# One-hots of all token columns at once in the routing of a mixture-of-experts layer

**Trace summary.** The page is one execution under the profiler, slowest core; times in us unless marked ns, Lnnn a source line. Parts: engine busy times, 40 slices in busy tenths (PEclk is TensorE's granted clock), DMA queues, the critical chain, the costliest instruction groups (busy, mean ns, idle before and its releaser), DMA issues. The chain is left out here.

```text
span 2999.6 us, 43864 instructions
## 1 busy us (share of the span) xinstructions
PE 2700.4 (90%) x14305; PEld 2140.3 (71%) x14306; DVE 1633.8 (54%) x3086; ACT 1033.6 (34%) x1888; POOL 431.5 (14%) x367
## 2 busy tenths in 40 slices
PE   6899999996999999999997999399999999999950
PEld 2688888885777779998996888367666666676630
DVE  2633345415888876666664555765544654532507
ACT  3422211114666654444444443022222222222224
POOL 0022211100000000000000000023332433332410
PEclk9899999998999999999998999599999999999985
DMA  6244455535334223323212443377866777864648
GB/s 230 62 135 134 141 181 176 180 104 147 105 91 111 78 66 85 90 82 83 87 42 70 141 140 122 121 297 267 329 244 247 306 280 296 304 222 161 207 177 360
DMA packets 135786, 502.41 MB, mean 167 GB/s; under 512 B 18868, under 2 KB 43524, under 8 KB 122064
## 3 DMA queue, kind: packets, MB, share of 16 engines
q1 hardware_dynamic: 101912, 386.56, 38.0%
q0 software_dynamic: 25680, 98.79, 9.4%
q10 hardware_dynamic: 8040, 15.10, 1.8%
HBM read 391.76 MB, written 100.24 MB: 164 GB/s over the span
## 5 line engine op out<-in xcount | busy, mean ns | idle before, releaser
L441 PE MATMUL prj_acc<-h,prj_w_hi 128*128 128x512 f32 x1600 | 499.1, 393 | 7.3 <-DVE prj_w_lo L666 7.2
L441 PEld LDWEIGHTS prj_acc<-h,prj_w_hi 128*128 128x128 f32 x1600 | 299.5, 188 | 69.4 <-DVE prj_w_lo L666 7.6
L1779 PE MATMUL ex_yp<-ex_w_down_raw,ex_hidT 128*128 128x512 f32 x752 | 338.1, 592 | 1.3 <-ACT ex_hidT L1834 1.3
L1874 DVE CAST ex_w_gate_hi<-ex_w_gate_raw 128x2048 fp32r<-128x2048 f32 x64 | 82.3, 1285 | 437.4 <-PE ex_gp L1750 337.2
L441 PE MATMUL prj_acc<-h,prj_w_lo 128*128 128x512 f32 x800 | 312.4, 390 | 0.0
L1001 PEld LDWEIGHTS fox_value<-unit_v,fox_probT 128*128 128x128 f32 x2176 | 270.8, 192 | 16.2 <-ACT fox_probT L1031 6.1
L1001 PE MATMUL fox_value<-unit_v,fox_probT 128*128 128x64 f32 x2176 | 275.7, 270 | 3.0 <-ACT fox_probT L1031 2.6
L1779 PEld LDWEIGHTS ex_yp<-ex_w_down_raw,ex_hidT 128*128 128x128 f32 x752 | 139.1, 190 | 140.4 <-issue 136.8
L1021 ACT ACTIVATE fox_prob<-fox_prob,fox_low 128x128 f32<-128x128 f32 (+15 forms) x128 | 153.6, 1200 | 114.5 <-DVE fox_low L1066 114.1
L441 PEld LDWEIGHTS prj_acc<-h,prj_w_lo 128*128 128x128 f32 x800 | 150.4, 188 | 32.3
L1066 DVE CUSTOM_DVE_ANT_0 fox_prob<-fox_score,unit_negf,fox_low 128x512 f32<-128x512 f32 (+3 forms) x192 | 124.9, 650 | 88.2 <-PE fox_score L968 52.0
(11 more groups left out here) (292 smaller groups left out, 5212.4 us busy)
## 6 DMA issues: line engine op xcount, KB each, us to landing
ex_w_gate_raw<-in_w_gate SPq DMA_DIRECT2D x32, 2048.0 KB, 9.8
ex_w_up_raw<-in_w_up SPq DMA_DIRECT2D x32, 2048.0 KB, 11.1
ex_w_down_raw<-in_w_down SPq DMA_DIRECT2D x32, 2048.0 KB, 10.0
w_raw<-in_w_in POOLq DMA_DIRECT2D x24, 512.0 KB, 5.3
unit_q_hi<-q_hi_d SPq DMA_DIRECT2D x32, 384.0 KB, 4.9
unit_q_lo<-q_lo_d SPq DMA_DIRECT2D x32, 384.0 KB, 5.1
mod_xs<-in_w_ada SPq DMA_DIRECT2D x8, 1024.0 KB, 7.0
prj_swapped<-prj_raw ACTq DMA_DIRECT2D x128, 64.0 KB, 2.0
```

The costliest lines, as they stand in the source:

```text
L441: mm = pe.matmul(bank, a_[:, k, :], b_(k, c), start=(k == 0 and a_ is w_hi[w] and b_ is h_hi), stop=(k == KT - 1 and a_ is w_lo[w]))
L1779: mm = pe.matmul(yp[half][:, :], hidT[:, k, :], t.raw["w_down"][:, at], start=(k == 0), stop=(k == FT - 1))
L1874: dve.tensor_copy(w_hi[name][:, at], t.raw[name][:, at]).then_inc(s_hi[name], 1)
```

**Starting point.**

| what | before |
|---|---|
| time, median of 3 runs (lowest to highest) | 2998.81 us (2997.58 to 3000.96) |
| the profiled execution: its time / its span | 3001.46 us / 2999.6 us |
| TensorE matmul, busy | 2700.4 us (90%) |
| VectorE, busy | 1633.8 us (54%) |
| ScalarE, busy | 1033.6 us (34%) |
| GpSimd, busy | 431.5 us (14%) |
| granted TensorE clock, mean of the span | 0.952 |

**Computes.**

```python
g_idx = jnp.argmax(g_logits, axis=-1)
e_sel = jnp.take_along_axis(e_logits, g_idx[:, None, None], axis=1)[:, 0]
top_v, top_i = lax.top_k(e_sel, 2)
expert_ids = g_idx[:, None] * 8 + top_i
order = jnp.argsort(expert_ids.reshape(M))            # M = 4096 pairs of token and expert
counts = jnp.bincount(flat_e, length=32)
padded = ((counts + 127) // 128) * 128                # blocks of 128 rows, one expert each
pend = jnp.cumsum(padded)
dest = pend[e] - padded[e] + (rank of the pair in its expert)
buf = jnp.zeros((P, D)).at[dest].set(xt[tok_sorted])  # rows gathered by block
block_e = searchsorted(pend, jnp.arange(n_blocks) * 128, side='right')
out = silu(xb @ w_gate[e]) * (xb @ w_up[e]) @ w_down[e]   # for each block
```

**Change tried.**

`iota[:, :, 0:TABLE]` and the like are views with a stride of zero. The block owners come from a product of a comparison on 32 partitions with a matrix of ones; the masks by group are one instruction over four axes; the one-hots of all 32 pairs are made in bf16 in whole-array instructions (the place one-hots in four parts of eight), and the token number is carried as two numbers, q + 1 and the partition, each in its own 66 columns of the table, put together at the end.

```diff
@@ -1470,22 +1470,27 @@
         cnt = tile("cnt", E)
         cnti, nbi = tile("cnti", E, dt=I32), tile("nbi", E, dt=I32)
         nb, ones = tile("nb", E), tile("ones_e", E)
-        ended = tile("ended", TABLE, E, dt=BF16)
-        owner = tile("owner", TABLE)
+        own_end = p.sb("own_end", [E, E])
+        end_col = p.sb("end_col", [E, 1])
+        ended = p.sb("ended", [E, TABLE], BF16)
         cum = tile("cum", E + 1)
         dest = tile("dest", 2, TB)
         desti, pi, bi = (tile(n, 2, TB, dt=I32) for n in ("desti", "pi", "bi"))
         pf, bf = tile("pf", 2, TB), tile("bf", 2, TB)
-        vals = tile("vals", 2, TB)
         tab, second, unused = (tile(n, TABLE) for n in ("tab", "second", "unused"))
-        at_p = [tile(f"at_p{i}", P) for i in range(2)]
-        at_b = [tile(f"at_b{i}", TABLE) for i in range(2)]
+        Q, QB = 2 * TB, 8
+        order = tile("order", Q, dt=BF16)
+        at_p = tile("at_p", Q, P, dt=BF16)
+        at_b = tile("at_b", Q, TABLE, dt=BF16)
+        val = tile("val", Q, 2, TABLE, dt=BF16)
+        both_vals = tile("both_vals", 2, TABLE)
         prefix = p.ps("prefix", [P, TB * E])
         totals = p.ps("totals", [P, TB * E])
-        table = p.ps("table", [P, TABLE])
+        table = p.ps("table", [P, 2, TABLE])
+        owner = p.ps("owner", [P, TABLE])
         s_v, s_a, s_cnt, s_at, s_tab = (p.sem(n) for n in
                                         ("r_dve", "r_exp", "r_counted", "r_onehots", "r_table"))
-        READY_G, READY_E, READY_B = [0], [0], [0]
+        READY_G, READY_E, READY_B, READY_O = [0], [0], [0], [0]
 
         with nc.Block() as block:
 
@@ -1518,18 +1523,17 @@
                 first_max(gl, gmax, geq, goh, gdesc, G)
                 L(dve.tensor_tensor(gexp[:, :, :], gl, wide(gmax, G), ALU.subtract))
                 READY_G[0] = st.n
-                for g in range(G):
-                    L(dve.tensor_tensor(emask[:, :, g, :], el[:, :, g, :], goh[:, :, g:g + 1].to_broadcast([P, TB, E8]), ALU.mult))
+                by_group = goh[:, :, :].unsqueeze(3).to_broadcast([P, TB, G, E8])
+                L(dve.tensor_tensor(emask[:, :, :, :], el, by_group, ALU.mult))
                 L(dve.tensor_reduce(esel[:, :, :], emask[:, :, :, :].rearrange("p t g e -> p t e g"), X, ALU.add))
                 first_max(esel[:, :, :], m1, eeq, oh1, edesc, E8)
                 L(dve.scalar_tensor_tensor(out=esel2[:, :, :], in0=oh1[:, :, :], scalar=-BIG, in1=esel[:, :, :], op0=ALU.mult, op1=ALU.add))
                 first_max(esel2[:, :, :], m2, eeq, oh2, edesc, E8)
                 L(dve.tensor_tensor(gap[:, :], m2[:, :], m1[:, :], ALU.subtract))
                 READY_E[0] = st.n
-                for g in range(G):
-                    gb = goh[:, :, g:g + 1].to_broadcast([P, TB, E8])
-                    L(dve.tensor_tensor(E1[:, :, g * E8:(g + 1) * E8], oh1[:, :, :], gb, ALU.mult))
-                    L(dve.tensor_tensor(E2[:, :, g * E8:(g + 1) * E8], oh2[:, :, :], gb, ALU.mult))
+                for chosen, oh in ((E1, oh1), (E2, oh2)):
+                    L(dve.tensor_tensor(chosen[:, :, :].rearrange("p t (g e) -> p t g e", g=G),
+                                        oh[:, :, :].unsqueeze(2).to_broadcast([P, TB, G, E8]), by_group, ALU.mult))
                 L(dve.tensor_tensor(both[:, :, :], E1[:, :, :], E2[:, :, :], ALU.add))
                 READY_B[0] = st.n
 
@@ -1559,13 +1563,10 @@
                 L(dve.tensor_copy(t.cum_blocks[:, 0:E + 1], cum[:, :]))
                 L(dve.tensor_scalar(t.cum_blocks[:, E + 1:E + 2], cum[:, E:E + 1], -1.0, None, ALU.add))
 
-                L(dve.tensor_tensor(ended[:, :, :], cum[:, 1:E + 1].unsqueeze(1).to_broadcast([P, TABLE, E]),
-                                    t.consts[:, C_IOTA:C_IOTA + TABLE].unsqueeze(2).to_broadcast([P, TABLE, E]), ALU.is_le))
-                L(dve.tensor_reduce(owner[:, :], ended[:, :, :], X, ALU.add))
-
-                for c in range(CHUNKS):
-                    L(dve.tensor_scalar(t.ready[:, c, :], owner[:, :], float(CHUNKS), float(c + 1), ALU.mult, ALU.add))
-                L(dve.tensor_scalar(t.ready[:, CHUNKS, :], owner[:, :], 16.0, 16.0, ALU.mult, ALU.add))
+                L(dve.tensor_tensor(own_end[:, :], cum[0:E, 1:E + 1], t.ident[0:E, 0:E], ALU.mult))
+                L(dve.tensor_reduce(end_col[:, :], own_end[:, :], X, ALU.add))
+                L(dve.tensor_scalar(ended[:, :], t.consts[0:E, C_IOTA:C_IOTA + TABLE], end_col[:, :], None, ALU.is_ge))
+                READY_O[0] = st.n
 
                 L(dve.tensor_scalar(cum[:, :], cum[:, :], float(P), None, ALU.mult))
                 L(dve.tensor_tensor(rank[:, :, :], rank[:, :, :], cum[:, 0:E].unsqueeze(1).to_broadcast([P, TB, E]), ALU.add))
@@ -1578,19 +1579,27 @@
                 L(dve.tensor_copy(pf[:, :, :], pi[:, :, :]))
                 L(dve.tensor_copy(bf[:, :, :], bi[:, :, :]))
 
-                L(dve.tensor_scalar(vals[:, 0, :], t.consts[:, C_TOKEN:C_TOKEN + TB], 1.0, None, ALU.add))
-                L(dve.tensor_scalar(vals[:, 1, :], t.consts[:, C_TOKEN:C_TOKEN + TB], 1.0 + S, None, ALU.add))
-                for q in range(2 * TB):
-                    n, i = divmod(q, TB)
-                    if q >= 2:
-                        dve.wait_ge(s_tab, q - 1)
-                    dve.tensor_scalar(at_p[q % 2][:, :], t.consts[:, C_IOTA:C_IOTA + P], pf[:, n, i:i + 1], None,
-                                      ALU.is_equal).then_inc(s_at, 1)
-                    dve.tensor_scalar(at_b[q % 2][:, :], t.consts[:, C_IOTA:C_IOTA + TABLE], bf[:, n, i:i + 1],
-                                      vals[:, n, i:i + 1], ALU.is_equal, ALU.mult).then_inc(s_at, 1)
-                dve.wait_ge(s_tab, 2 * TB)
-
-                L(dve.tensor_copy(tab[:, :], table[:, :]))
+                iota = t.consts[:, C_IOTA:C_IOTA + P].unsqueeze(1)
+                flat = [x[:, :, :].rearrange("p n t -> p (n t)") for x in (pf, bf)]
+                L(dve.tensor_scalar(order[:, :], t.consts[:, C_IOTA:C_IOTA + Q], 1.0, None, ALU.add))
+                L(dve.tensor_tensor(at_b[:, :, :], iota[:, :, 0:TABLE].to_broadcast([P, Q, TABLE]),
+                                    flat[1].unsqueeze(2).to_broadcast([P, Q, TABLE]), ALU.is_equal))
+                L(dve.tensor_tensor(val[:, :, 0, :], at_b[:, :, :], order[:, :].unsqueeze(2).to_broadcast([P, Q, TABLE]), ALU.mult))
+                L(dve.tensor_scalar(val[:, :, 1, :], at_b[:, :, :], t.consts[:, C_TOKEN:C_TOKEN + 1], None, ALU.mult))
+                for q in range(0, Q, QB):
+                    dve.tensor_tensor(at_p[:, q:q + QB, :], iota.to_broadcast([P, QB, P]),
+                                      flat[0][:, q:q + QB].unsqueeze(2).to_broadcast([P, QB, P]), ALU.is_equal).then_inc(s_at, 1)
+
+                dve.wait_ge(s_cnt, 3)
+                for c in range(CHUNKS):
+                    L(dve.tensor_scalar(t.ready[:, c, :], owner[:, :], float(CHUNKS), float(c + 1), ALU.mult, ALU.add))
+                L(dve.tensor_scalar(t.ready[:, CHUNKS, :], owner[:, :], 16.0, 16.0, ALU.mult, ALU.add))
+                dve.wait_ge(s_tab, Q)
+
+                L(dve.tensor_copy(both_vals[:, :, :], table[:, :, :]))
+                L(dve.scalar_tensor_tensor(out=tab[:, :], in0=both_vals[:, 0, :], scalar=float(P), in1=both_vals[:, 1, :],
+                                           op0=ALU.mult, op1=ALU.add))
+                L(dve.tensor_scalar(tab[:, :], tab[:, :], float(1 - P), 0.0, ALU.add, ALU.max))
...
@@ -1612,9 +1621,12 @@
                 flat = both[:, :, :].rearrange("p t e -> p (t e)")
                 pe.matmul(prefix[:, :], t.before_bf[:, :], flat, start=True, stop=True).then_inc(s_cnt, 1)
                 pe.matmul(totals[:, :], t.ones_bf[:, :], flat, start=True, stop=True).then_inc(s_cnt, 1)
-                for q in range(2 * TB):
-                    pe.wait_ge(s_at, 2 * q + 2)
-                    pe.matmul(table[:, :], at_p[q % 2][:, :], at_b[q % 2][:, :], start=(q == 0), stop=(q == 2 * TB - 1)).then_inc(s_tab, 1)
+                pe.wait_ge(s_v, READY_O[0])
+                pe.matmul(owner[:, :], t.ones_bf[0:E, :], ended[:, :], start=True, stop=True).then_inc(s_cnt, 1)
+                for q in range(Q):
+                    pe.wait_ge(s_at, q // QB + 1)
+                    pe.matmul(table[:, :, :].rearrange("p v n -> p (v n)"), at_p[:, q, :], val[:, q, :, :].rearrange("p v n -> p (v n)"),
+                              start=(q == 0), stop=(q == Q - 1)).then_inc(s_tab, 1)
 
 
 def experts(nc, a, t):
```

**Effect.** The edit saved 0.55% of the run time.

| what | before | after |
|---|---|---|
| time, median of 5 runs (lowest to highest) | 2998.81 us (2996.20 to 3001.19) | 2983.33 us (2981.59 to 2983.99) |
| ratio, 95% interval | | 0.9945 (0.9933 to 0.9957) |
| the profiled execution: time / span | 3001.46 / 2999.6 us | 2983.39 / 2981.5 us |
| routing, first VectorE instruction to the end of the last | 52.6 us | 36.2 us |
| granted TensorE clock, mean of the span | 0.952 | 0.956 |

What follows compares the result with a forecast made beforehand. VectorE's chain of linked instructions in routing was taken to bound the kernel. Terms 8.3 + 0.7 - 0.6 + 4.1 + 1.7 gave 14.2 us, taken as 14.8 us, so 2984 us, range 2980 to 2988.5 us.

Steps and rivals of the forecast that it cites:

- the sum of the terms: Whole change: 8.3 + 0.7 - 0.6 + 4.1 + 1.7 = 14.2 us saved; the forecast took 14.8 us.
- a faster instruction that did not become faster: One-hot loop, product with the order: if bf16 runs faster there, 1.1 us more saved than 14.2 us.
- A shorter routing shifts everything behind it: Route to experts: experts start when VectorE's chain is done and issue their own loads, so everything behind shifts rigidly.
- The feared loss in the weight stream: Experts' first loads and gathers: an earlier start could lose all the gain and more, near 3006 us; given little chance.
- Two buffer pairs make the engines wait for each other: Old one-hot loop: VectorE and TensorE wait for each other, two token columns take 1.3 us, the loop 21.2 us.
- Whole arrays, and bf16: One-hot loop: block comparison 2.4 us, four place parts 4.6 us together, product with the order 2.4 us.
- the new form of the one-hot loop: Whole-array instructions replacing the 21.2 us loop: 12.9 us, including the wait for TensorE's last products.
- The wait for the last products: End of the one-hot loop: about 2 us until TensorE has worked off the last eight products, bf16 instead of float32.
- The product with the partition number: One-hot loop, one tensor and a scalar per partition, bf16: between 0.7 and 2.4 us, taken as 1.3.
- The owners and the masks: Ahead of the loop: owner comparison and sum become three small instructions, 4.1 us less; twelve masks become three, 1.7 us less.
- two more table instructions: On the table: two more short instructions cost 0.6 us.

**Why the prediction was right, and where its terms were off.**

The main cause of the 15.5 us is that routing, one chain of linked VectorE instructions that everything behind waits for, became 16.4 us shorter (52.6 to 36.2 us). The forecast was 14.8 us less and 2984 us; measured were 2983.33 us (ratio 0.9945, 0.9933 to 0.9957). The mechanism was right, but that the number came so near is in part luck: the sum of the terms, 14.2 us, was 2.2 us short of what routing saved, 0.6 us was added for a faster instruction that did not become faster, and the time fell by 0.9 us less than routing.

**A shorter routing shifts everything behind it.** This held. Over five changed kernels the saving in routing and the saving in time go together: 16.4 and 15.5 us for the whole change, 9.9 and 9.8 us for the loop alone, 6.7 and 7.7 us for small float32 one-hots with 32 buffer pairs, 5.4 and 5.9 us for the same in bf16, 4.5 and 3.4 us for whole arrays in float32. The differences are up to 1.1 us; the two medians of the kernel before lie 0.6 us apart. The traces show the shift directly: from the end of routing to the end of the span it was 1062.4 us before, 1061.5 us in the kernel after, and 1060.8 to 1062.7 us in the four others. The feared loss in the weight stream did not come: VectorE waited 99.7 us for the gate weights before and 99.6 us after, 10 times each, at most 15.5 and 15.4 us at a time.

**Two buffer pairs make the engines wait for each other.** This held, and it is the largest single part: with 32 float32 pairs, and no other edit, the loop fell from 21.6 to 14.9 us and the kernel from 2999.45 to 2991.76 us. VectorE's 15 waits for a free buffer, 5.4 us in all, were gone. After that the two engines run side by side at almost the same step: 0.42 us for a pair on VectorE, 0.43 us for a product on TensorE.

**Whole arrays, and bf16.** Here single terms were mis-sized. The prediction put the new form of the one-hot loop at 12.9 us; it took 11.5 us. The wait for the last products was put at about 2 us and was 1.0 us (from 1916.62, the end of the last place part, to the copy at 1917.66), part of it filled by the ready rows, the three small instructions that write out the block owners. The product with the partition number was put at 1.3 us and took 0.77 us. The two small instructions ahead of the old loop, 0.4 us, had been left out of what the change removes. On the other side, the prediction half counted on 1.1 us from a faster product of the block one-hots with their order number in bf16; it took 2.36 us, exactly as in float32. By the Trainium skill, "VectorE: DVE Perf Modes", section "What auto-detection actually checks", a two-source instruction gets two elements per cycle only if every tensor of it is 16-bit with a step of one, while a one-source instruction between such tensors in SBUF can reach four. Here the order is repeated with a step of zero, so the 2.36 us agree with it; that the step is the reason was not tested. The one-source product agrees too: 0.77 us in bf16, 1.32 us in float32 for the same 2,112 elements.

Each half of the form alone is slower than small float32 one-hots with 32 buffer pairs, whose loop took 14.9 us. Whole arrays in float32 need 16.6 us, because TensorE's float32 products end 5.7 us behind VectorE; small one-hots in bf16 need 15.7 us, because VectorE is then the pace; together they need 11.3 us.

**The owners and the masks.** Right to a tenth of a microsecond. The owners with the ready rows took 5.5 us of the chain and now take 0.7 us (1900.56 to 1901.26), the ready rows having gone into the wait for TensorE; the twelve masks took 3.9 us and now take 2.2 us. With the loop changed alone, routing took 42.7 us against 36.2 us for the whole change, so these parts together give the other 6.5 us.

The sum from the two traces: 10.2 (loop) + 4.8 (owners and ready rows) + 1.7 (masks) - 0.6 (two more table instructions) = 16.1 us of 16.4 us. The rest, about 0.3 us, lies between the last instruction for the combining weights and the first one on the counts, 0.51 us from start to start before and 0.25 us after; why, the traces do not show.

Not tried: the product with the order in a form whose operands all have a step of one, and the masks and owners without the loop.

**What to carry to other kernels.**

Where two engines pass small pieces back and forth through two buffers, first look at the step of the loop against each engine's own step: here 0.65 us a pair against 0.42 us on VectorE and 0.43 us on TensorE, and buffers alone gave two thirds of the loop's gain. After that both engines had to be made faster together: with whole arrays in float32 TensorE held the loop at 16.6 us, with small one-hots in bf16 VectorE held it at 15.7 us. A chain that all engines wait for may be costed instruction by instruction from rows with the same element count; here its saving arrived at the end to within about 1 us.

**What the runs showed of the hardware that was not expected.**

- Busy time over records overstates a product's cost. In the kernel before, two float32 products of 66 columns show 1.12 us together, which I read as 0.56 us each; run back to back at the same clock level (0.50) 32 of them took 13.92 us, 0.43 us from one to the next, with weight loads 13.73 us of it. Each product leaves two records of 0.42 us, and they start 0.21 us apart, so the second half of a record lies under the next one; only behind the last record does it show as time of its own.
- The cost of float32 products did not grow with the columns as I had scaled it. The 32 products of 132 columns took 8.97 us, less than the 32 of 66 columns with 13.92 us: in the first the granted clock was 0.54 from 1921 to 1925 us and 1.00, the 2.4 GHz level, from 1925 to 1931 us; in the second it stayed at 0.50, the 1.2 GHz level, for all of 14 us, although products ran without a break in both. At the same level the columns made no visible difference: 11 records of 132 columns fell into 2 us and 21 records of 66 columns into 4 us, both at 0.50, against 21 records of 132 columns in 2 us at 1.00. Why the clock rose in one kernel and not in the other the runs do not settle.
- After the bf16 products, too, the clock had risen, but not for long. In the kernel after it was 1.00 from 1918 to 1920 us, with TensorE idle since 1917.6 us, and 0.50 again from 1922 us on; in the corresponding stretch before it stayed at 0.50. The first gate products of the experts began at 1930.5 us at the lower level, 0.63 us each, and fell to 0.39 us at 1934.4 us. So the traces show no gain from the earlier rise: this fall came 14.4 us behind the end of routing, against 14.8 us in the kernel with 32 float32 pairs, whose clock had stayed at 0.50, and 15.7 us before. In the six kernels that point lies between 14.3 and 16.6 us, which may be part of the 1 us or so by which the saving in time differs from the saving in routing.

```profile
1918.00:1920.00 2.00, 0.00 (x0) 0.00 (x0) 1.72 (x8) 0.00 (x0) 0.00 (x0) 1.00 0.00 0
1920.00:1922.00 2.00, 0.00 (x0) 0.00 (x0) 1.45 (x2) 0.31 (x1) 0.59 (x2) 0.66 0.00 0
1922.00:1924.00 2.00, 0.00 (x0) 0.00 (x0) 2.00 (x1) 0.00 (x0) 0.69 (x1) 0.50 0.32 47
```
